# The second block of an eight-core model kernel: weight loads, step sizes and transposes put elsewhere among the xb units

### What does this kernel compute?

```python
def second_block(x, meta_tokens, ...):
    h = jnp.concatenate([meta, x], axis=1)            # 16 + 256 tokens of 1024
    u = rmsnorm_2(h, norm_mix_w[l])
    proj = u @ w_in[l]                                # z, xbc (xs, B, C), dt_raw, conf_in
    y_ssd = ssd_mixer(z, xbc, dt_raw, ...)
    y_conf = conformer_conv(conf_in, ...)
    h = h + jnp.concatenate([y_ssd, y_conf], axis=-1) @ w_out[l]
    h = h + peer_ffn(rmsnorm_2(h, norm_ffn_w[l]), ...)
    return rmsnorm_2(h, norm_final_w)[:, N_META:]

def ssd_mixer(z, xbc, dt_raw, conv_w, conv_b, dt_bias, a_log, d_skip, norm_w):
    xbc = jax.nn.silu(causal_depthwise_conv(xbc, conv_w, conv_b))      # 4 taps
    xs, bm, cm = jnp.split(xbc, ...)
    dt = jax.nn.softplus(dt_raw + dt_bias)                             # the step sizes
    y = ssd_chunked(xh, dt, -jnp.exp(a_log), bm, cm) + d_skip * xh
    y = y * jax.nn.silu(z)
    return y * lax.rsqrt(mean over each of 4 groups of y * y + EPS) * norm_w

def conformer_conv(u, conv_w, conv_b, ln_g, ln_b):
    a, g = jnp.split(u, 2, axis=-1)
    h = causal_depthwise_conv(a * jax.nn.sigmoid(g), conv_w, conv_b)   # 31 taps
    return jax.nn.silu(layer norm of h, with ln_g and ln_b)
```

### Which lines change?

The C weights (`load_own_to(O_Z)`) are issued behind the sixth xb load, so ahead of the seventh; the last output loads of the ring one xb load later. On TensorE the step products stand behind unit 1, the step sizes and the Z units behind unit 2, the turns of Z behind unit 3; the two sums of the layer norm behind units 8 and 9, in another bank; all of the transposes of xs (`turn_inputs`, two of them behind unit 10, one behind the last unit and its mixed states, one behind the first eight output units) have banks of their own. ScalarE makes the softplus of the step sizes at n = 3, makes most taps (`tap`) at the end of a turn of the loop instead of its beginning, and moves silus and copies accordingly. VectorE and GpSimd are reordered to match, and the two normalizations of halves come together behind both halves. The squares are added by four pairs on VectorE, and four matmuls with ones add the pairs, where before VectorE added all eight and one matmul followed.

The diff, with one line of context:

```diff
...
             load_own_to(NEARLY + u - U_F2 - 22)
+        if u == U_XB + 5:
+            load_own_to(O_Z)
         if u == U_XB + 6:
...
             load_own_to(O_OUT + 6)
-        if u == U_XB + 8:
+        if u == U_XB + 9:
             load_own_to(O_OUT + 14)
...
         row_unit(2 + u // 8, XG[:, c, :], ring(u), c == 0, c == 7).then_inc(s["own"], 1)
-        if u == 4:
-            tile_sum(6, SQ2, 4, 1, LEFT + SEQ)
+        if u == 5:
+            e.wait_ge(s["tree"], 13)
+            for c in range(0, 8, 2):
+                t = e.matmul(ps[6][:, 0:LEFT + SEQ], ones, SQ2[:, c, :], start=c == 0, stop=c == 6)
+            t.then_inc(s["ssum"], 1)
         if u == 10:
...
         e.wait_ge(s["ld"], 3)
-        if p:
-            e.wait_ge(s["xt"], 2 * p)
-        else:
-            e.wait_ge(s["rr"], 2)
-        for k, bank, place in ((1, (6, 3)[p % 2], 0), (2, (6, 3)[p % 2], 256), (0, (2, 2, 1, 1)[p], 256)):
+        if p == 0:
+            e.wait_ge(s["stat_rs"], 1)
+        if p == 1:
+            e.wait_ge(s["lw"], 3)
+        if p >= 2:
+            e.wait_ge(s["xt"], 2 * p - 2)
+        for k, bank, place in ((1, (6, 3)[p % 2], 0), (2, (6, 3)[p % 2], 256), (0, (2, 7, 1, 4)[p], 256)):
             at, n = chunk[k]
...
         e.wait_ge(s["lw_p"], 3)
-        e.wait_ge(s["xt"], 4 if p < 2 else 2 * p + 2)
+        e.wait_ge(s["xt"], 2 * p + 2)
         for k in range(3):
...
             c_turns()
+            step_products()
+        if n == 2:
+            step_sizes()
             z_units()
-        if n == 2:
+        if n == 3:
             z_turns()
-            step_products()
-        if n == 3:
-            step_sizes()
         if n == 5:
...
         if n == 8:
+            e.wait_ge(s["rr"], 2)
+            stat_sum(1, 2, 0, LNR[:, 1, :])
+        if n == 9:
+            stat_sum(3, 2, 32, LNR[:, 0, :])
+        if n == 10:
             turn_inputs(0)
-        if n == 9:
             turn_inputs(1)
-            e.wait_ge(s["lw"], 3)
-            stat_sum(1, 7, 384, LNR[:, 1, :])
-        if n == 10:
-            stat_sum(3, 7, 448, LNR[:, 0, :])
-            mixed_states(0)
-            mixed_states(1)
+    mixed_states(0)
+    mixed_states(1)
+    turn_inputs(2)
     e.wait_ge(s["ln_s"], 1)
     out_units(0, 4)
-    turn_inputs(2)
-    out_units(4, 8)
     group_sums(0)
     mixed_states(2)
+    out_units(4, 8)
     turn_inputs(3)
-    e.wait_ge(s["yc"], 4)
-    out_units(8, 12)
     mixed_states(3)
     group_sums(1)
-    keep_warm(4, WARM_OUT, 256)
+    e.wait_ge(s["yc"], 7)
+    out_units(8, 12)
+    keep_warm(5, WARM_OUT, 256)
     e.wait_ge(s["yc"], 8)
...
-    keep_warm(4, 1, 256)
+    keep_warm(5, 1, 256)
     row_turns(0, 3, OTS)
-    keep_warm(4, WARM_WQ, 256)
+    keep_warm(5, WARM_WQ, 256)
...
     e.activation(SGM, ps[2][:, :], ACT.Sigmoid, scale=RWZ[:, 0:1]).then_inc(s["sg"], 1)
-    set_table(ACT.Silu)
+    set_table(ACT.Exp)
...
         e.activation(XTK12[:, :, at], pair(ps[(6, 3)[p % 2]][:, :]), ACT.Copy).then_inc(s["xt"], 1)
-        e.activation(XTK0[0:16, at], ps[(2, 2, 1, 1)[p]][0:16, 256:512], ACT.Copy).then_inc(s["xt"], 1)
+        e.activation(XTK0[0:16, at], ps[(2, 7, 1, 4)[p]][0:16, 256:512], ACT.Copy).then_inc(s["xt"], 1)
...
             e.activation(CT, ps[2][:, 0:256], ACT.Copy, scale=RWZ[:, 0:1]).then_inc(s["cz_a"], 1)
-        tap(n)
-        if n == 1:
-            hi_to(U_XB + 5)
-            e.wait_ge(s["own"], O_OUT)
-            e.activation(ZT, ps[3][:, 0:256], ACT.Silu, scale=RWZ[:, 1:2]).then_inc(s["cz_a"], 1)
-        if n == 2:
-            silu_pair(0)
-        if n == 4:
-            silu_pair(1)
-            e.wait_ge(s["cx"], 9)
-            e.activation(flat(CC), flat(CC), ACT.Silu).then_inc(s["xs"], 1)
             e.activation(AN[:, 0:16], V("alog", 0, 16), ACT.Exp).then_inc(s["dt_a"], 1)
+        if n == 3:
             e.wait_ge(s["dt_v"], 2)
...
             e.activation(DA, DX, ACT.Ln, bias=one_col).then_inc(s["dt_a"], 1)
+            e.wait_ge(s["own"], O_OUT)
+            e.activation(ZT, ps[3][:, 0:256], ACT.Silu, scale=RWZ[:, 1:2]).then_inc(s["cz_a"], 1)
+        if n == 4:
+            silu_pair(0)
+        if n == 5:
+            silu_pair(1)
+            e.wait_ge(s["cx"], 9)
+            e.activation(flat(CC), flat(CC), ACT.Silu).then_inc(s["xs"], 1)
         if n == 6:
...
             silu_pair(3)
+        tap(n)
         if n == 9:
-            turned(0)
-        if n == 10:
-            turned(1)
             sqrt_table()
             e.wait_ge(s["stat_mm"], 2)
-            e.activation(LNR[:, 0, :], ps[7][:, 448:480], ACT.Sqrt, bias=eps5, scale=1.0 / 1024).then_inc(s["stat_rs"], 1)
-    silu_pair(4)
-    e.wait_ge(s["ln"], 4)
-    e.activation(flat(CV), flat(CV), ACT.Silu).then_inc(s["ln_s"], 1)
+            e.activation(LNR[:, 0, :], ps[2][:, 32:64], ACT.Sqrt, bias=eps5, scale=1.0 / 1024).then_inc(s["stat_rs"], 1)
+            set_table(ACT.Silu)
+        if n == 10:
+            silu_pair(4)
+            e.wait_ge(s["ln"], 4)
+            e.activation(flat(CV), flat(CV), ACT.Silu).then_inc(s["ln_s"], 1)
+            turned(0)
+            turned(1)
     turned(2)
     silu_pair(5)
+    turned(3)
     sqrt_table()
...
     group_root(0)
-    turned(3)
     group_root(1)
...
         row_factor(i, YA_FF + (4, 6)[i], YV_FF + (5, 7)[i])
+    def square_pair(p):
+
+        e.wait_ge(s["sq"], SQ_IN2 + p + 1)
+        e.tensor_tensor(SQ2[:, 2 * p, :], SQ2[:, 2 * p, :], SQ2[:, 2 * p + 1, :], ALU.add).then_inc(s["tree"], 1)
+
     for c in range(8):
...
         if c % 4 == 3:
+            if c == 7:
+                square_pair(0)
+                square_pair(1)
             at = slice(c - 3, c + 1)
...
-    sum_tiles(3, SQ2, SQ_IN2, LEFT + SEQ)
+    square_pair(2)
+    square_pair(3)
     e.tensor_copy(XSEL, XP[:, :, bass.ds(first_own, WIN)]).then_inc(s["xg"], 1)
...
         if n == 1:
+            long_conv(0)
             e.wait_ge(s["cz_mm"], 1)
...
                           [:, :, :, HALO - 3:WIN]).then_inc(s["cx"], 1)
-        if n % 2:
-            conv_pair(n // 2)
-        if n == 2:
-            long_conv(0)
-            e.wait_ge(s["cz_mm"], 2)
-            e.tensor_copy(tiled(ZS), ps[7][:, 256:512].rearrange("p (j g t) -> p j g t", j=2, g=4)).then_inc(s["zs"], 1)
-            long_conv(1)
+            conv_pair(0)
             e.wait_ge(s["dt_mm"], 1)
             e.tensor_copy(DTS[0:32, :], ps[2][0:32, 0:SEQ]).then_inc(s["dt_v"], 1)
-        if n == 3:
+        if n == 2:
+            long_conv(1)
             e.wait_ge(s["dt_mm"], 2)
             e.tensor_tensor(t3(DT), t3(ps[6][:, 0:48]), rows(V("dtb", 0, 16), 3), ALU.add).then_inc(s["dt_v"], 1)
-            long_conv(2)
-        if n == 4:
-            long_conv(3)
+        if n == 3:
             e.wait_ge(s["dt_a"], 4)
...
             e.scalar_tensor_tensor(t3(DX), t3(DT), -1.0, rows(AN[:, 0:16], 3), ALU.mult, ALU.mult).then_inc(s["dt_v"], 1)
+            long_conv(2)
+            conv_pair(1)
+            e.wait_ge(s["cz_mm"], 2)
+            e.tensor_copy(tiled(ZS), ps[7][:, 256:512].rearrange("p (j g t) -> p j g t", j=2, g=4)).then_inc(s["zs"], 1)
+        if n == 4:
+            long_conv(3)
         if n == 5:
             long_conv(4)
+            conv_pair(2)
             e.wait_ge(s["r_mm"], 1)
...
             long_conv(6)
+            conv_pair(3)
             decay_logs(2)
         if n == 8:
-            decayed(0)
-            decayed(1)
-            decayed(2)
             long_conv(7)
...
             e.tensor_reduce(LNR[:, 1, :], by_token(CV), AX.X, ALU.add).then_inc(s["stat_sq"], 1)
+            decayed(0)
+            decayed(1)
+            decayed(2)
         if n == 9:
             e.wait_ge(s["stat_mm"], 1)
-            e.scalar_tensor_tensor(CV, rows(ps[7][:, 384:416], 8), -1.0 / 1024, CV, ALU.mult, ALU.add).then_inc(s["ln"], 1)
+            e.scalar_tensor_tensor(CV, rows(ps[2][:, 0:32], 8), -1.0 / 1024, CV, ALU.mult, ALU.add).then_inc(s["ln"], 1)
             e.wait_ge(s["ln"], 1)
...
             e.tensor_tensor(CV, CV, cols(V("lng", 0, 8), OWN), ALU.mult).then_inc(s["ln"], 1)
+            conv_pair(4)
         if n == 10:
...
             e.tensor_tensor(CV, CV, cols(V("lnb", 0, 8), OWN), ALU.add).then_inc(s["ln"], 1)
+        if n == 11:
+            conv_pair(5)
...
                         ALU.add).then_inc(s["yc"], 1)
-        e.wait_ge(s["yc"], 4 * half + 1)
+        e.wait_ge(s["yc"], 3 * half + 1)
         e.wait_ge(s["zs"], 1)
         e.tensor_tensor(YC[:, at, :], YC[:, at, :], ZS[:, at, :], ALU.mult).then_inc(s["yc"], 1)
-        e.wait_ge(s["yc"], 4 * half + 2)
+        e.wait_ge(s["yc"], 3 * half + 2)
         e.tensor_tensor(SQY[:, at, :], YC[:, at, :], YC[:, at, :], ALU.mult).then_inc(s["stat_sq"], 1)
...
         e.wait_ge(s["stat_ri"], 2 + half)
-        e.wait_ge(s["yc"], 4 * half + 3)
+        e.wait_ge(s["yc"], 3 * half + 3)
         y_groups = YC[:, at, :].rearrange("p (g i) t -> p g i t", i=2)
...
     gated_half(0)
```

(6 more changed lines are left out.)

### What did one profiled run look like?

How to read it: one execution, slowest core, us unless ns; L and a number is a source line. 1 busy time by engine, 2 the same in 40 slices (tenths; PEclk the granted TensorE clock), 3 DMA queues, 4 the chain that set the end, 5 groups by cost and what they waited for, 6 DMA issues and landing times.

```text
span 600.0 us, 8190 instructions; the slowest of 8 cores (588.4 to 600.0 us)
## 1 busy us (share of the span) xinstructions
PE 497.0 (83%) x3233; PEld 370.2 (62%) x3233; DVE 333.4 (56%) x606; ACT 251.9 (42%) x423; POOL 111.2 (19%) x100
## 2 busy tenths in 40 slices
PE   5999999999999999999999987989688804445445
PEld 1999777676899999888888625787655400000000
DVE  2885865554976675744444684276433537725343
ACT  4657745545746556534343552154432320020003
POOL 0100000000000000000000015366300077766600
PEclk8999999999999999999999999889878956655658
DMA  8855422133168886575699569973459089999990
GB/s 237 285 175 174 134 77 71 47 130 114 63 178 292 273 284 203 171 215 179 176 303 335 164 182 333 341 264 105 145 183 312 4 240 329 332 330 331 331 325 31
DMA packets 35319, 125.95 MB, mean 210 GB/s; under 512 B 4210, under 2 KB 4978, under 8 KB 35154
## 3 DMA queue, kind: packets, MB, share of 16 engines
q1 hardware_dynamic: 25634, 91.14, 47.6%
q0 software_dynamic: 9216, 33.56, 16.8%
q10 hardware_dynamic: 432, 0.75, 0.5%
HBM read 125.30 MB, written 0.13 MB: 209 GB/s over the span
## 4 chain that ended last, share of the span: by engine, by line
PE 55%; issue 16%; DMA 10%; POOL 7%; DVE 6%; ACT 5%; another core or an unknown queue 1%; SPq 0%; POOLq 0%; DVEq 0%; ACTq 0%
PE ps L451 7%; PE ps L452 6%; PE ps L453 6%; PE ps L743 5%; PE ps L745 5%; PE ps L744 5%; DMA spare<-in_w_up,plain 3%; DMA DEEP<-in_w_own 3%; DMA raw<-in_w_down,plain 2%; PE ps L766 2%; POOL spare L2119 2%; DMA raw<-in_w_in 2%; PE ps L639 2%; POOL DEEP L2110 2%; POOL raw L2110 1%
## 5 line engine op out<-in xcount | busy, mean ns | idle before, releaser
L1444 DVE TENSOR_TENSOR W<-raw,W 128x1024 fp32r<-128x1024 f32 x100 | 122.9, 1236 | 99.4 <-ACT W L1057 99.2
L1057 ACT ACTIVATE W<-raw 128x1024 fp32r<-128x1024 f32 x105 | 109.9, 1053 | 75.4 <-PE ps L745 43.0
L451 PE MATMUL ps<-XH,W 128*128 128x256 f32 (+1 forms) x368 | 108.0, 293 | 0.7 <-ACT plain1a L1162 0.7
L452 PE MATMUL ps<-XL,W 128*128 128x256 f32 (+1 forms) x368 | 106.6, 290 | 0.0
L453 PE MATMUL ps<-XH,W 128*128 128x256 f32 (+1 forms) x368 | 106.0, 288 | 0.0
L451 PEld LDWEIGHTS ps<-XH,W 128*128 128x128 f32 x368 | 71.5, 194 | 2.6 <-issue 1.0
L1028 PE MATMUL ps<-spare,plain 128*32 128x512 f32 x80 | 31.9, 1006 | 48.8 <-DMA spare<-in_w_up,plain 26.0
L453 PEld LDWEIGHTS ps<-XH,W 128*128 128x128 f32 x368 | 71.8, 195 | 0.0
L452 PEld LDWEIGHTS ps<-XL,W 128*128 128x128 f32 x368 | 71.6, 194 | 0.2 <-issue 0.2
L743 PE MATMUL ps<-W,F 128*128 128x512 f32 x128 | 51.1, 399 | 0.0
L1028 PEld LDWEIGHTS ps<-spare,plain 128*32 128x32 f32 x80 | 4.1, 134 | 75.2 <-issue 66.7
(11 more groups left out here) (333 smaller groups left out, 942.9 us busy)
## 6 DMA issues: line engine op xcount, KB each, us to landing
raw<-in_w_ff SPq DMA_DIRECT2D x64, 512.0 KB, 4.8
DEEP<-in_w_own SPq DMA_DIRECT2D x50, 512.0 KB, 10.6
raw<-in_w_in SPq DMA_DIRECT2D x17, 512.0 KB, 5.9
raw<-in_w_xb SPq DMA_DIRECT2D x12, 512.0 KB, 6.6
raw<-in_w_out SPq DMA_DIRECT2D x8, 512.0 KB, 3.5
spare<-in_w_own SPq DMA_DIRECT2D x6, 512.0 KB, 5.1
raw<-in_w_kv SPq DMA_DIRECT2D x4, 512.0 KB, 3.5
raw<-in_w_own SPq DMA_DIRECT2D x4, 512.0 KB, 3.4
```

What stands on the lines that cost most here:

```text
L451: e.matmul(out, wh, xh, start=first, stop=False, skip_group_check=shared)
L452: e.matmul(out, wh, xl, start=False, stop=False, skip_group_check=shared)
L1057: e.activation(parts_at(u)[0], source(u), ACT.Copy).then_inc(s["hi"], 1)
L1444: e.tensor_tensor(low_, source(u), high_, ALU.subtract).then_inc(s["lo"], 1)
```

### How long did it take before?

| | |
|---|---|
| time, median of 3 runs | 602.78 us (600.75 to 604.84) |
| time of the profiled execution | 602.13 us |
| its span (slowest core), all cores | 600.0 us (588.4 to 600.0) |
| TensorE busy (matmul) | 497.0 us, 83% |
| VectorE, ScalarE, GpSimd busy | 333.4, 251.9, 111.2 us |
| DMA | 125.95 MB, mean 210 GB/s |
| chain that ended last, by engine | TensorE 55%, issue 16%, DMA 10%, GpSimd 7%, VectorE 6%, ScalarE 5% |

### What was expected?

TensorE was taken to bound the stretch from 340 to about 466 us, with serial work behind it. Gains of 5.3, 2.5, 1.0, 4.5, 2.9 and 1.0 less 3.5 made 13.7 us, forecasting 589 us, range 582 to 598 us.

### What happened to the run time?

Faster: a run takes 2.7% less time than it did.

The changed kernel took 588.06 us (median of four executions) beside 603.81 us for the kernel before. The ratio is 0.9733, 95% interval 0.9697 to 0.9769: faster by 2.7%.

A forecast was written before the change was run, and what follows sets the result against it.

The forecast's parts named there:

- The wait for the Z weights: TensorE at the Z units: C's loads issued earlier and Z used later remove the whole wait, 5.29 us.
- The wait of 2.48 us ahead of the decay sums: TensorE ahead of the decay sums: step sizes coming some 13 us earlier remove this wait, counted as 2.5 us.
- The squares' sum: TensorE ahead of the squares' sum: a gap of 2.42 us goes, four matmuls replace one (0.75 us); gain 1.0 us.
- The waits of 3.15, 1.35 and 2.94 us in the tail: Moved turns remove 3.15 and 1.35 us; starting the convolution's normalization one unit earlier removes 2.94 us; counted as 4.5 and 2.9 us.
- New waits ahead of the two sums of the layer norm: TensorE behind units nine and ten: sums coming right after their VectorE work wait anew, a cost of about 1.5 us.
- The clock: TensorE in the changed stretch: fewer gaps may give back 1 us through the clock.
- Late query weights: Ten loads behind the output units: the query weights may land late, a cost of about 2 us.
- The rival in which moved ScalarE and VectorE work holds units four to eleven back: Units four to eleven wait a microsecond or two each, eating all gain; about 606 us; no separate chance given.

### Why was the prediction right, and where its terms were not?

The forecast was 589 us, faster; the kernel took 588.06 us, 15.7 us less by the medians, where a gain of 13.7 us had been added up. That the sum came out so near is in part luck, as the terms show. The direction and the place were right: TensorE carries the stretch from the gate units to the turns of the output, it lost time there in waits for inputs, and the work behind the stretch passed the gain on (137.3 us from there to the end before, 136.5 us after).

The main cause of the outcome: the new order takes waits out of TensorE's stream, and with them the slow clock behind them. In the median core the stretch shrank by 14.9 us, from 115.6 to 100.7 us. Idle time fell by 9.1 us, from 17.0 to 7.9 us; busy time fell by 6.2 us, from 99.1 to 92.9 us, although 1.4 us of matmuls were added for the squares, so a faster clock gave 7 to 8 us. With only the order from unit 8 on (of the twelve weight units of this stretch) put back, the kernel took 595.4 and 596.0 us, and the end of the stretch went from 42.8 back to 49.5 us: about half of the gain lies there. With only the squares' sum put back, the part ahead of the first xb unit went from 16.8 to 19.5 us in the median core; the kernel was 0.5% (some 3 us) slower than the changed one, a difference within the noise of the times.

Term by term:

- The wait for the Z weights, taken as 5.3 us: too large. 5.29 us was the slowest core; the median of the eight cores was 1.7 us. The reason given was only half of it. With C's loads alone moved ahead in the kernel before, no core waited for Z, but the time fell by 0.4% only; with C's loads alone put back in the changed kernel, no core waited for Z either. The load's move and the use's move do the same work. What the early load is still good for showed elsewhere: without it ScalarE waited 0.39 to 5.38 us for one of the last xb loads, in all eight cores, and the kernel took 590.27 us, 2 to 3 us more, though the intervals of the two ratios overlap.
- The wait of 2.48 us ahead of the decay sums, which the earlier step sizes were to end: gone. It was missed that this wait was paid twice. The stretch behind it ran at a mean clock of 0.77 or 0.87 of the full 2.4 GHz, that is partly at 1.2 GHz. Behind the wait, in the kernel before, 75 matmuls without a pause took 14.60 us; they took 11.60 us after. With the wait filled by matmuls whose result nobody uses, and nothing else changed, they took 11.6 us in all eight cores.
- The squares' sum, with its wait of 2.42 us gone and three matmuls added, taken as 1.0 us: right for the four cores whose clock had held (17.9 to 16.8 us), too small for the others (19.6 to 16.8 us).
- The waits of 3.15, 1.35 and 2.94 us in the tail: gone, and one of 1.49 us that had not been counted.
- New waits ahead of the two sums of the layer norm, taken as 1.5 us: too small. They were 1.06 and 3.35 us, and three smaller ones among the output units, of 0.56, 1.03 and at most 0.56 us, had not been counted. The wait of 3.35 us was no matter of order alone. The square that feeds it took 4.16 us, where it had taken 0.42 us in the kernel before, since GpSimd was now at work beside it. With GpSimd made to wait until the layer norm's gain product was done, the square took 0.43 us, the wait was gone, the part from the B-times-C products to the last of the twelve units took 18.7 us in every core (21.1 to 24.0 us without this) and the kernel 585.65 us.
- The clock, taken as 1 us: this is the step that failed most. It was 7 to 8 us. The trace before had shown it: 0.91, 0.77, 0.88 and 0.84 in four stretches of one core that hold waits or follow one.
- Late query weights, charged with 2 us: no such wait was found on TensorE in any core.

So the sum came out near the truth because its errors went both ways. The gain at Z was taken 3.6 us too large and the new waits some 5 us too small; against that, the clock was taken 6 to 7 us too small, the wait of 1.49 us was not counted, and the 2 us of late query weights did not come. The rival in which moved ScalarE and VectorE work holds units four to eleven back, and eats the gain, came true only in the 4.4 us of the two waits for the layer norm.

The Trainium skill, in "TensorE: Matmul & The Clock Gate", section "What's actually happening", says that TensorE's rate is set by how busy it has been. The filled gap agrees: a granted clock of 1.00 in place of 0.77 or 0.87.

### What carries over to other kernels?

A wait in TensorE's stream is priced with the granted clock of the stretch behind it: count the same matmuls at full clock, and add the difference to the wait. The price varies by core: behind the same wait of 2.42 us four cores kept the full clock and four lost 1.5 to 1.7 us. Read a wait on all cores before it enters a sum, since the slowest core can show 5.3 us where the median shows 1.7 us. When VectorE's work is moved so that it runs beside GpSimd's, look for products of two SBUF inputs among both.

### What did the runs show of the hardware that was not expected?

- A VectorE product of two SBUF inputs, 0.42 us by itself, stood for 4.16 us while GpSimd ran four instructions back to back from 410.29 to 415.64 us, and ended at 415.93 us, 0.3 us behind the last, so it was not finished between them. All eight cores show the 4.16 us. A VectorE operation with one input in PSUM (L1830, 0.41 us at 411.33 us) ran during the same GpSimd work undisturbed. The Trainium skill, "SBUF — State Buffer", section "Who interferes with whom", says that a VectorE instruction with two SBUF inputs contends with a GpSimd instruction that reads SBUF; the trace agrees, by the 4.16 us and by the 0.43 us with GpSimd held back.
- Matmuls whose result nobody uses, in place of a gap of 2.48 us, kept the clock at 1.00 for the next 11.6 us, in eight cores of eight. Behind the gap itself the mean clock was 0.77 in five cores and 0.87 in three.
- In the changed kernel the eight cores agree to 0.1 us over each part of the stretch up to the B-times-C products (16.8, 10.3, 19.1 and 11.6 us), where TensorE has no wait, and part only behind the waits that follow.
